# RWKV inverse crossing the partition halves, a gMLP scale as scalar_tensor_tensor, and a front piece among the mLSTM numerators

**Profile.** How to read it: one execution, slowest core, us unless ns; L and a number is a source line. 1 busy time by engine, 2 the same in 40 slices (tenths; PEclk the granted TensorE clock), 3 DMA queues, 4 the chain that set the end, 5 groups by cost and what they waited for, 6 DMA issues and landing times.

```text
span 2089.3 us, 39763 instructions
## 1 busy us (share of the span) xinstructions
PE 2064.0 (99%) x15866; PEld 2024.2 (97%) x15866; DVE 726.6 (35%) x1123; ACT 765.1 (37%) x939; POOL 1454.9 (70%) x1104
## 2 busy tenths in 40 slices
PE   9999999999999999999999999999999999999997
PEld 8999999999999999999999999999999999999997
DVE  5667644578322222647413611111000111111112
ACT  5354343434422222333334633333333333333332
POOL 7787755569765554678776777777777767777775
PEclk9999999999999999999999999999999999999999
DMA  7655645555544433477644444444544444444552
GB/s 255 206 176 197 200 153 191 187 169 173 164 144 134 130 120 105 130 258 261 221 158 134 143 150 146 156 143 145 154 148 154 144 156 143 150 150 144 151 153 96
DMA packets 124399, 338.90 MB, mean 162 GB/s; under 512 B 14964, under 2 KB 51428, under 8 KB 123912
## 3 DMA queue, kind: packets, MB, share of 16 engines
q1 hardware_dynamic: 106416, 315.73, 47.2%
q10 hardware_dynamic: 17880, 21.70, 2.9%
HBM read 313.50 MB, written 23.89 MB: 161 GB/s over the span
## 4 chain that ended last, share of the span: by engine, by line
PE 55%; POOL 25%; issue 19%; POOLq 0%; DVE 0%; DVEq 0%; ACT 0%
POOL w_lo L1465 25%; PE banks_g L1495 16%; PE banks_g L1496 16%; PE banks_g L1494 16%; PE banks_g L1627 1%; PE banks_g L1629 1%; PE banks_m L1629 1%; PE banks_m L1628 1%; PE banks_g L1628 1%; PE banks_m L1627 1%; PE banks_g L1656 0%; PE banks_g L1657 0%; PE banks_g L1660 0%; PE banks_m L1495 0%; PE banks_m L1496 0%
## 5 line engine op out<-in xcount | busy, mean ns | idle before, releaser
L1465 POOL TENSOR_TENSOR w_lo<-w_raw,w_hi 128x512 fp32r<-128x512 f32 (+1 forms) x1096 | 1448.6, 1347 | 614.1 <-ACT w_hi L1920 292.8
L1494 PE MATMUL banks_g<-x_hi,w_hi 128*128 128x320 f32 x3168 | 992.5, 313 | 0.3 <-ACT arena L872 0.3
L1496 PE MATMUL banks_g<-x_hi,w_lo 128*128 128x320 f32 x3168 | 980.0, 309 | 0.0
L1495 PE MATMUL banks_g<-x_lo,w_hi 128*128 128x320 f32 x3168 | 979.9, 309 | 0.0
L1494 PEld LDWEIGHTS banks_g<-x_hi,w_hi 128*128 128x128 f32 x3168 | 595.8, 188 | 8.2 <-issue 2.4
L1495 PEld LDWEIGHTS banks_g<-x_lo,w_hi 128*128 128x128 f32 x3168 | 596.2, 188 | 1.6
L1496 PEld LDWEIGHTS banks_g<-x_hi,w_lo 128*128 128x128 f32 x3168 | 596.0, 188 | 0.0
L1920 ACT ACTIVATE w_hi<-w_raw 128x1024 fp32r<-128x1024 f32 x196 | 206.1, 1057 | 446.4 <-PE banks_g L1496 404.6
L1801 ACT ACTIVATE w_hi<-w_raw 128x1024 fp32r<-128x1024 f32 (+1 forms) x240 | 249.6, 1041 | 240.1 <-PE banks_g L1496 239.1
L1495 PE MATMUL banks_g<-a_lo,w_hi 128*128 128x320 f32 x704 | 217.4, 309 | 0.0
L1496 PE MATMUL banks_g<-a_hi,w_lo 128*128 128x320 f32 x704 | 217.4, 309 | 0.0
(11 more groups left out here) (376 smaller groups left out, 1820.8 us busy)
## 6 DMA issues: line engine op xcount, KB each, us to landing
w_raw<-in_w_f SPq DMA_DIRECT2D x211, 512.0 KB, 3.8
w_raw<-in_w_fi SPq DMA_DIRECT2D x176, 512.0 KB, 3.6
w_raw<-in_w_fo SPq DMA_DIRECT2D x64, 512.0 KB, 3.4
front_scratch<-ev ACTq DMA_DIRECT2D x106, 160.0 KB, 2.6
w_raw<-in_w_br SPq DMA_DIRECT2D x32, 512.0 KB, 4.6
w_raw<-in_w_o SPq DMA_DIRECT2D x32, 512.0 KB, 3.6
arena<-front_scratch SPq DMA_DIRECT2D x25, 640.0 KB, 5.6
w_raw<-in_w_fo SPq DMA_DIRECT2D x32, 384.0 KB, 3.0
```

The lines of the kernel that those rows point to most:

```text
L1465: low = nc.gpsimd.tensor_tensor(w_lo[:, q % RING, c0:c1], w_raw[:, q % RING, c0:c1], w_hi[:, q % RING, c0:c1].bitcast(F32), ALU.subtract)
L1494: pe.matmul(out, wh, hi[:, k0 + k, :], start=first and k == 0, stop=False)
L1495: pe.matmul(out, wh, lo[:, k0 + k, :], start=False, stop=False)
L1496: mm = pe.matmul(out, wl, hi[:, k0 + k, :], start=False, stop=last and k == tiles - 1)
```

**Old kernel.**

| | before |
|---|---|
| time, median of 3 runs | 2093.37 us (2088.93 to 2096.23) |
| profiled execution, its own time | 2091.1 us |
| profiled execution, span | 2089.3 us |
| granted TensorE clock | 0.995 |
| PE busy | 2064.0 us (99%) |
| GpSimd (POOL) busy | 1454.9 us (70%) |
| ScalarE (ACT) busy | 765.1 us (37%) |
| VectorE (DVE) busy | 726.6 us (35%) |
| chain that ended last | PE 55%, POOL 25%, issue 19% |

**Task.**

```python
# layer
z = einsum('btd,dp->btp', rmsnorm(x), w_in)            # the "front"
# gMLP: v = layernorm(gelu(z_v)) * ln_g + ln_b;  s = tril(ws) @ v + bias
# RWKV-7, per head and token
sa = einsum('bhvk,bhk->bhv', S, -kk_t)
S  = S * w_t + sa[..., None] * (kk_t * a_t) + v_t[..., None] * k_t
o  = einsum('bhvk,bhk->bhv', S, r_t)
# mLSTM, per chunk
s   = einsum('bhtd,bhsd->bhts', q, k) * exp(logD - m_t)
num = einsum('bhts,bhsd->bhtd', s, v) + sc * einsum('bhvk,bhtk->bhtv', C, q)
```

**Change tried.** In RWKV each level multiplies the running inverse T by I + P (h_E) instead of multiplying by P and adding T on VectorE; a product with the identity carries T along at the first level, and the levels of a prompt chunk alternate between source and target halves, as those of the sample chunk do from its second level on. The gMLP scale and shift changes from tensor_scalar to scalar_tensor_tensor with the shift broadcast. In the mLSTM numerators the fill goes from two pieces to one, and the three products of one weight tile of a further piece are issued ahead of each of the 8 small products with C. The 7 products of 512 columns ahead of the feed-forward part become 8 of 320 columns with one and the same weight.

```diff
--- before.py
+++ after.py
@@ -243,6 +243,8 @@
         vh = Views(limit=13 * 256)
         (h_N, h_Q, h_F, h_ak, h_rb, h_rk, h_T, h_P2, h_Q2, h_E, h_btok, h_ktok, h_vtok) = [
             vh.take(4, 64) for _ in range(13)]
+        h_levels = arena[:, 6 * 256:9 * 256].rearrange("p (h e) -> p h e", e=64)
+        h_powers = arena[:, 7 * 256:9 * 256].rearrange("p (h e) -> p h e", e=64)
         h_masked = arena[:, 4 * 256:6 * 256].rearrange("p (h e) -> p h e", e=64)
         h_turned = arena[:, 10 * 256:13 * 256].rearrange("p (h e) -> p h e", e=64)
         c_d = arena[:, 1414:1414 + 4 * T].rearrange("p (a b) -> p a b", a=4)
@@ -375,7 +377,7 @@
             b, i = plan[key]
             eng.wait_ge(S(f"bank_read{b}"), i + 1)
 
-        def mixers_pe(pe, pieces):
+        def mixers_pe(pe, pieces, piece_rows):
 
             def fill(name, n):
                 at[name] = pieces(n)
@@ -472,7 +474,7 @@
                 filled(pe.matmul(o[0:64, 384:448], e_k[:, TP:T], e_q[:, TP:T], start=True, stop=True,
                                  skip_group_check=True), "D_qk", h)
 
-                fill(("D_num_", h), 2)
+                fill(("D_num_", h), 1)
                 was_read(pe, "D_qk", h)
                 was_read(pe, "D_vtok", h)
                 pe.wait_ge(S("D_E"), 4 * h + 4)
@@ -481,9 +483,12 @@
                 pe.matmul(o[:, 0:TP], e_vtok[:, 0, 0:P], e_E[:, 0:TP], start=True, stop=False)
                 pe.matmul(o[:, P:TP], e_vtok[:, 1, 0:P], e_E[:, TP:TP + P], start=False, stop=False)
                 pe.matmul(o[:, TP:T], e_vtok[0:64, 2, 0:P], e_E[0:64, 384:448], start=False, stop=False)
+                row = piece_rows()
                 for b in range(NS):
+                    next(row)
                     mm = pe.matmul(o[:, TP + LS * b:TP + LS * b + LS], d_C[:, b, :], d_qs[:, LS * b:LS * b + LS],
                                    start=False, stop=b == NS - 1)
+                next(row, None)
                 filled(mm, "D_num", h)
                 pe.wait_ge(S("D_den_in"), 4 * (h + 1))
                 single(ones, d_den, "D_den", h)
@@ -586,24 +591,27 @@
 
                 fill(("C_QI", n), 2)
                 pe.wait_ge(S("C_QI"), n + 1)
+                side = 1 if smp else 0
                 pair = opened("C_p2")
-                heads(pair, 0, (of(h_Q), of(h_N), 1, 1))
-                closed(heads(pair, 1, (of(h_N), of(h_Q), 1, 1)), "C_p2")
+                if not smp:
+                    heads(pair, 0, (eye, of(h_T), 1, 0))
+                heads(pair, 1, (of(h_Q), of(h_N), 1, side))
+                closed(heads(pair, 2, (of(h_N), of(h_Q), 1, side)), "C_p2")
                 fill(("C_2", n), 1)
                 was_read(pe, "C_p2", n)
                 pair = opened("C_p4")
-                heads(pair, 0, (of(h_P2), of(h_T), 1, 1))
-                heads(pair, 1, (of(h_Q2), of(h_P2), 1, 1))
-                closed(heads(pair, 2, (of(h_P2), of(h_Q2), 1, 1)), "C_p4")
+                heads(pair, 0, (of(h_E), of(h_T), side, 1 - side))
+                heads(pair, 1, (of(h_Q2), of(h_P2), side, 1 - side))
+                closed(heads(pair, 2, (of(h_P2), of(h_Q2), side, 1 - side)), "C_p4")
                 fill(("C_4", n), 1)
                 was_read(pe, "C_p4", n)
                 pair = opened("C_t4")
-                mm = heads(pair, 0, (of(h_P2), of(h_T), 1, 1))
+                mm = heads(pair, 0, (of(h_E), of(h_T), 1 - side, side))
                 if not smp:
-                    closed(heads(pair, 1, (of(h_Q2), of(h_P2), 1, 1)), "C_t4")
+                    closed(heads(pair, 1, (of(h_Q2), of(h_P2), 1, 0)), "C_t4")
                     fill(("C_8", n), 1)
                     was_read(pe, "C_t4", n)
-                    closed(heads(opened("C_t8"), 0, (of(h_P2), of(h_T), 1, 1)), "C_t8")
+                    closed(heads(opened("C_t8"), 0, (of(h_E), of(h_T), 0, 1)), "C_t8")
 
                     fill(("C_8t", n), 1)
                     was_read(pe, "C_t8", n)
@@ -1036,7 +1044,8 @@
             link(v.reciprocal(b_std, b_std)); sync()
             link(tt(b_v, b_v, bc(b_std, 1, C4), ALU.mult)); sync()
             for c in range(C4):
-                ts(b_v[:, c, :], b_v[:, c, :], V("ln_g", c), V("ln_b", c), ALU.mult, ALU.add).then_inc(S("B_v"), 1)
+                stt(b_v[:, c, :], b_v[:, c, :], V("ln_g", c), V("ln_b", c).broadcast_to([P, T]), ALU.mult,
+                    ALU.add).then_inc(S("B_v"), 1)
             upto(dve, "B_v")
             dve.wait_ge(S("B_gelu_u"), 1)
             for c in range(C4):
@@ -1278,6 +1287,9 @@
                 def copied(dst, key, slot):
                     return v.tensor_copy(split(dst), made(key, slot, dst.shape[1] // 4))
 
+                def one_more(dst, key, slot):
+                    return tt(split(dst), made(key, slot), like(dst, "ident2"), ALU.add)
+
                 def added(dst, key, slot):
                     return tt(split(dst), split(dst), made(key, slot), ALU.add)
 
@@ -1295,20 +1307,22 @@
                 copied(h_turned, late, 1).then_inc(read(*late), 1)
                 full(dve, "C_p2", n)
                 was_read(dve, *near)
-                link(copied(h_P2, ("C_p2", n), 0))
-                put(copied(h_Q2, ("C_p2", n), 1), *use("C_p2", n))
+                link(one_more(h_E, ("C_p2", n), 1))
+                if smp:
+                    put(copied(h_powers, ("C_p2", n), 1), *use("C_p2", n))
+                else:
+                    put(copied(h_levels, ("C_p2", n), 0), *use("C_p2", n))
                 full(dve, "C_p4", n)
-                link(added(h_T, ("C_p4", n), 0))
-                link(copied(h_P2, ("C_p4", n), 1))
-                put(copied(h_Q2, ("C_p4", n), 2), *use("C_p4", n))
+                link(one_more(h_E, ("C_p4", n), 1))
+                put(copied(h_levels, ("C_p4", n), 0), *use("C_p4", n))
                 sync()
                 full(dve, "C_t4", n)
                 if not smp:
-                    link(added(h_T, ("C_t4", n), 0))
-                    put(copied(h_P2, ("C_t4", n), 1), *use("C_t4", n))
+                    link(one_more(h_E, ("C_t4", n), 1))
+                    put(copied(h_T, ("C_t4", n), 0), *use("C_t4", n))
                     sync()
                     full(dve, "C_t8", n)
-                    put(added(h_T, ("C_t8", n), 0), *use("C_t8", n))
+                    put(copied(h_T, ("C_t8", n), 0), *use("C_t8", n))
                     full(dve, "C_z", n)
                     link(copied(h_P2, ("C_z", n), 0))
                     put(copied(h_Q2, ("C_z", n), 1), *use("C_z", n))
@@ -1325,7 +1339,7 @@
                     full(dve, "C_u", n)
                     put(copied(h_F, ("C_u", n), 0), *use("C_u", n))
                 else:
-                    put(added(h_T, ("C_t4", n), 0), *use("C_t4", n))
+                    put(copied(h_T, ("C_t4", n), 0), *use("C_t4", n))
                     full(dve, "C_u0", n)
                     put(copied(h_N, ("C_u0", n), 0), *use("C_u0", n))
                     full(dve, "C_rhs", n)
@@ -1603,7 +1617,24 @@
                     front_done[0] = p + 1
                 return front_done[0]
 
-            mixers_pe(pe, pieces)
+            def piece_rows():
+                p = front_done[0]
+                b, half = p // 2 % 4, p % 2
+                if half == 0:
+                    pe.wait_ge(S(f"evac{b}"), p // 8 + 1)
+                pe.wait_ge(S("w_lo_made"), p + (RING + 1))
+                for k in range(8):
+                    wh, wl = [w[:, p % RING, k * P:(k + 1) * P] for w in (w_hi, w_lo)]
+                    out = G[b][:, 0:T]
+                    pe.matmul(out, wh, x_hi[:, 8 * half + k, :], start=p % 2 == 0 and k == 0, stop=False)
+                    pe.matmul(out, wh, x_lo[:, 8 * half + k, :], start=False, stop=False)
+                    mm = pe.matmul(out, wl, x_hi[:, 8 * half + k, :], start=False, stop=half == 1 and k == 7)
+                    if k == 7:
+                        mm.then_inc(S("w_used"), 1)
+                        front_done[0] = p + 1
+                    yield k
+
+            mixers_pe(pe, pieces, piece_rows)
             at["end"] = pieces(END_MORE)
             at["turns"] = pieces((NFRONT - pieces(0)) % 8)
             if at["turns"] < NFRONT:
@@ -1644,8 +1675,7 @@
                     for b in range(4):
                         pe.wait_ge(S(f"evac{b}"), use_ff[0][b] + 1)
                     pe.wait_ge(S("w_lo_made"), FF0 + (RING + 1))
-                    for n in range(7):
-                        pe.matmul(G[3], w_hi[:, 0, P * (n % 4):P * (n % 4) + P], w_hi[:, 0, 0:512], start=True, stop=True)
+                    idle_products(w_hi[:, 0, 0:P], w_hi[:, 0, 0:T], G[3], 8)
                     for p in range(8):
                         pe.wait_ge(S("w_lo_made"), FF0 + p + (RING + 1))
                         tiles = first_tiles(p)
```

**Predicted.** The prediction took TensorE, busy 99% of the span, to bound the kernel. It summed 7.7 us from the RWKV inverse and 0.8 us from idle products to 8.5 us saved: 2085 us, range 2079 to 2092.

**Effect.**

| | before | after |
|---|---|---|
| time, median | 2093.37 us | 2081.48 us (2080.82 to 2082.96) |
| profiled execution, span | 2089.3 us | 2080.2 us |
| PE busy | 2064.0 us | 2057.8 us |
| VectorE (DVE) busy | 726.6 us | 730.8 us |
| TensorE's waits on issue in RWKV | 3.9 us in two | 0.3 us in one |

What follows compares the result with a forecast made beforehand.

Steps and rivals of the forecast that it cites:

- What shortens TensorE's own work in the mixer stages reaches the end nearly whole: Mixer stages: TensorE, busy 99% of the span, sets the time, so its savings count nearly whole; VectorE's there do not.
- A set of heads (8 fp32 products of 64x64, 16 recorded ones) costs 0.47 us on one half and 0.23 across the halves, 7.7 us in all: RWKV inverse: crossing halves saves 1.7 us in each of four prompt chunks, 0.9 us in the sample chunk, 7.7 us together.
- VectorE's longer reading stays under a front piece: RWKV inverse levels: VectorE's reading grows some 0.1 us a level, hidden under a front piece of 3.5 us.
- Small products among large ones are worth about nothing: mLSTM numerators, 16 small products in 1.95 us: a large product between pairs hides one weight load only, about nothing saved.
- The gMLP form is worth nothing: gMLP scale, wait 2.73 us: new form reads SBUF while GpSimd works, 1.61 us against 1.38 us median; nothing counted.
- Shorter idle products save 0.8 us: Idle products, 3.33 us: eight narrower ones end about 2 us sooner, x_hi comes about 0.8 us sooner; 0.8 us saved.
- some 12 us: Whole kernel: all of TensorE's listed waits together, beside its being busy 99% of the span.

**Why the prediction was right, and what it left out.**

The main cause of the 11.9 us is in the RWKV part of the change, and it is two things. Some 7 us are products that cross the partition halves. The other 5 us are waits of TensorE for its own instructions, which the old stream had at two places and the new one does not. The forecast of 8.5 us counted 7.7 us for the first, 0.8 us for shorter idle products and nothing for the second. The measured time lay within its range although 5 of the 11.9 us had no term in the sum: the width of the range covered them, which is luck and not foresight.

"What shortens TensorE's own work in the mixer stages reaches the end nearly whole": held for the RWKV part. With that part alone the kernel took 2082.1 us beside 2093.8, and the levels, the steps that build the inverse, lie under no other engine. What the idle products save, outside these stages, did not reach it (below).

"A set of heads (8 fp32 products of 64x64, 16 recorded ones) costs 0.47 us on one half and 0.23 across the halves, 7.7 us in all": held, a little too large. The two traces give 7.2 us. With the new form kept on one half the kernel took 2090.7 us beside 2081.5 for the changed one, 9.2 us for 40 sets, 0.23 us each; less 1.9 us for the four added sets this is 7.3 us.
"VectorE's longer reading stays under a front piece": held. VectorE is busy 4.2 us longer, and no wait of TensorE on it in the levels appeared.

"Small products among large ones are worth about nothing": held, at 0.05 us a head for the worse. The first large product behind a small pair takes 0.23 us to the next start instead of 0.15, where the prediction had a load hidden at one end and others still to be waited for.

"The gMLP form is worth nothing": held for the size that was counted. The new instruction has a median of 1.54 us against 1.38. TensorE's wait at this place went from 2.73 to 2.99 us, but it is not steady: it was 2.1 to 2.9 us in five profiles with the old form and 3.0, 3.1 and 3.7 us in three with the new one. The Trainium skill, in "SBUF — State Buffer", section "SBUF: two separate sides", says that VectorE with two SBUF inputs and a GpSimd instruction that reads SBUF share a port pair that one of them holds for a whole instruction; the trace agrees as far as an instruction of 320 columns takes 1.54 us here, while GpSimd works, and 0.55 us elsewhere in this kernel, while GpSimd is idle.

"Shorter idle products save 0.8 us": failed, they saved nothing at the end. The idle products are large products without use, issued ahead of the feed-forward part until its input x_hi is there. The 3.33 us that they took were not their size: the granted clock was 0.50 while they ran, and in a profile where it was 1.00 the same seven took 1.86 us. With the eight shorter ones the first product with x_hi started 0.9 us sooner, but the clock was then 0.52 in the 2.2 us that held the first real products, and 0.1 us was left behind them. The slow clock is not what keeps the gain from the end, though. In the kernel with every level on one half it was 1.00 here, TensorE ran 1.0 us ahead, and then waited 0.8 us for VectorE's ssum, the sum of squares of the next norm. That sum was ready 35.5 to 36.1 us after TensorE's last wait ahead of the idle products in all eight profiles, also where TensorE was 1.0 us ahead. From that wait to the end all eight took 950.8 to 951.3 us. All three parts without RWKV gave 2093.8 beside 2093.8 us.

What failed in the sum is what it left out. The prediction took all of TensorE's waits as "some 12 us" and priced none of the two on issue (waits for nothing that the profile shows), 3.9 us. They stand at joins between chunks, where 384 of TensorE's instructions follow each other in 3.2 us. They are not chance: each of three profiles of the old RWKV stream has two, of 3.9, 4.9 and 5.3 us, at the same two places, and the three profiles with the new RWKV code, on one half or across, have one of at most 0.5. With 96 useless recorded products added to the old kernel, so that its instruction blocks fell elsewhere, it took 2089.6 us beside 2094.3 and had none; less the 1.4 us of those products the waits, with the slow clock behind them, cost 6 us. With 64 useless products in chunk 0 alone the waits moved to the two earlier joins and the time stayed (2095.5 beside 2094.3). The changed kernel adds a set to every prompt chunk, 32 instructions with the weight loads, and so moved its blocks by accident: 7.2 and some 5 us make up the 11.9 us.

Why the old kernel stops for 2.1 us in one profile and 3.0 in another at the same instruction can be read from the traces. TensorE went on 2.2 to 2.4 us after the start of a packet of its instruction queue at all eleven waits on issue, and that packet started 2.3 us after the join's first change of block in the one profile and 2.9 us after it in the other. What holds the packet back is open.

**What to carry to other kernels.**

Small products of 64x64 pay for the combinations of source and target half that they use, so let each level of a chain write the other half than it reads. Where hundreds of tiny TensorE instructions follow each other, look for waits on issue in the middle of a loop, and shift the stream (to break the run with a front piece should do too, but was not tried) before crediting a change of arithmetic with the difference. Before pricing time saved ahead of a wait, look at the wait behind it: here VectorE's sum came no sooner when the products ahead of it did.

**What the runs showed of the hardware.**

An instruction stream of TensorE can run dry. With 384 instructions in 3.2 us it stopped for 1.2 to 3.0 us where two changes of block, 256 instructions apart, lay within the run, and for 0.3 to 0.5 us where the second lay just behind it. The stop ended 2.2 to 2.4 us after the start of a packet of the instruction queue, each time.

A stop can cost more than its own length. After four of the eight long ones, those of 3.0, 2.7, 2.5 and 2.2 us, the granted clock was 0.50 for 3.4 us (1.2 instead of 2.4 GHz), and the 48 large products behind took 8.2 to 8.8 us instead of 7.24; after the others, of 1.2 to 2.1 us, it stayed at 1.00. Taken with the products around them, the two stops made the old stream 4.4, 6.9 and 8.8 us longer in its three profiles (two of the old kernel, one of all the change but the RWKV part), and these executions took 2091.1, 2093.9 and 2095.4 us. That agrees with stops of changing length as the reason why the old kernel spread over 2089 to 2097 us and the changed one over 2080.8 to 2083.0, as far as three profiles can show it.
